# A search for double picks without gates, over 31 of 32 tiles, with 8 tiles gathered ahead of it

**Profile.** One profiled execution on the slowest core, in us unless ns is written; L12 is line 12 of the kernel. 1 busy time (PEld: TensorE's weight loads), 2 busy tenths in 40 slices (PEclk: granted clock), 3 DMA queues, 4 the chain that ended last, 5 costly groups with the idle time before them and its releaser, 6 DMA issues. The chain is left out here.

```text
span 428.2 us, 4956 instructions; the slowest of 8 cores (425.1 to 428.2 us)
## 1 busy us (share of the span) xinstructions
PE 312.9 (73%) x1975; PEld 142.3 (33%) x1975; DVE 206.1 (48%) x471; ACT 69.8 (16%) x181; POOL 58.2 (14%) x48
## 2 busy tenths in 40 slices
PE   4999999999978899855676519984667557455355
PEld 1344444444334654122233315561212112111123
DVE  4623000000552401030086299999799966867474
ACT  2531000000412300000030048500201110000011
POOL 2000000000000000000005001603034260362300
PEclk9999999999989658968596677995586875665668
DMA  8999999999999999999999999999999999999960
GB/s 214 330 332 347 331 343 339 340 332 347 334 347 331 336 335 340 335 330 347 344 328 334 336 343 344 338 344 338 340 341 347 337 341 341 347 338 346 336 250 31
DMA packets 16248, 139.55 MB, mean 326 GB/s; under 512 B 2125, under 2 KB 2509, under 8 KB 4313
## 3 DMA queue, kind: packets, MB, share of 16 engines
q1 hardware_dynamic: 10832, 75.77, 52.6%
q0 software_dynamic: 5056, 63.08, 42.8%
q10 hardware_dynamic: 336, 0.37, 0.4%
HBM read 142.99 MB, written 0.26 MB: 335 GB/s over the span
## 5 line engine op out<-in xcount | busy, mean ns | idle before, releaser
L417 POOL DMA_INDIRECT ring<-in_peer_uv,rows x30 | 46.9, 1562 | 327.9 <-DVE rows L1296 218.8
L828 PE MATMUL psum<-ring,hT 128*32 128x384 f32 x248 | 38.3, 703 | 32.7 <-DVE hT L1436 22.5
L1331 DVE SCALAR_TENSOR_TENSOR ring<-ring,keep,rows_sb 128x2048 f32<-128x2048 f32 x20 | 46.9, 2350 | 23.8 <-DMA ring<-in_peer_uv,rows 23.8
L723 PE MATMUL psum<-ring,qpT 128*32 128x256 f32 x256 | 24.9, 536 | 18.4 <-DMA ring<-in_w_pq 17.9
L810 PE MATMUL psum<-rows_sb,ckv 32*128 32x512 f32 x96 | 22.0, 1001 | 19.8 <-DVE ring L1344 19.2
L1165 DVE COPY qp<-psum 128x512 f32<-128x512 f32 x1 | 0.7, 691 | 71.3 <-PE psum L514 71.3
L497 PE MATMUL psum<-ring,hT 128*128 128x512 f32 x64 | 34.9, 626 | 0.0
L1344 DVE SCALAR_TENSOR_TENSOR ring<-ring,psum 128x2048 f32<-128x2048 f32 x15 | 34.3, 2288 | 0.9 <-PE psum L810 0.4
L489 PE MATMUL psum<-ring,hT 128*64 128x512 f32 x128 | 31.3, 633 | 0.0
L1331 DVE SCALAR_TENSOR_TENSOR ring<-ring,rows_sb 128x2048 f32<-128x2048 f32 x12 | 27.3, 2283 | 2.7 <-PE psum L800 2.7
L997 ACT ACTIVATE acted<-dot 128x1 f32<-128x1 f32 (+1 forms) x32 | 6.5, 203 | 124.8 <-DVE ring L1344 80.4
(11 more groups left out here) (271 smaller groups left out, 424.2 us busy)
## 6 DMA issues: line engine op xcount, KB each, us to landing
ring<-in_w_ch SPq DMA_DIRECT2D x16, 1024.0 KB, 22.0
ring<-in_w_wo SPq DMA_DIRECT2D x16, 1024.0 KB, 26.6
ring<-in_w_pq SPq DMA_DIRECT2D x16, 1024.0 KB, 32.7
ring<-in_w_b SPq DMA_DIRECT2D x8, 1024.0 KB, 20.1
ring<-in_w_kvq SPq DMA_DIRECT2D x8, 960.0 KB, 20.5
ring<-in_w_uq SPq DMA_DIRECT2D x3, 768.0 KB, 16.2
ring<-in_x_all SPq DMA_DIRECT2D x2, 1024.0 KB, 9.8
ring<-in_w_uk SPq DMA_DIRECT2D x2, 1024.0 KB, 13.7
```

Source lines behind the costliest of these rows:

```text
L417: pool.indirect_dma_start(o, None, source, bass.IndirectOffsetOnAxis(ap=index, axis=0), bounds_check=pieces * N_KEYS * N_KEYS - 1, oob_is_ ...
L723: last = mm(ps[batch][rows_of(j), 0:2 * D_HALF], h1T[:, k % J, (k // J) * T:(k // J + 1) * T], w[:, kk, j], start=k == 0, stop=k == KT - 1)
L828: mm(out_most[rows_of(j), :], mixing[:, g, :], v_part(g, j, 0, 3), start=False, stop=False)
L1331: ins = nc.vector.scalar_tensor_tensor(out=spare_slot if owner else slot("u", g), in0=slot("u", g), scalar=1.0 if g < KEPT else keep[:, g: ...
```

**Old kernel.**

| | before |
|---|---|
| device time, median of 3 | 428.91 us (428.67 to 432.35) |
| span of the profiled execution, slowest core | 428.2 us (all cores 425.1 to 428.2) |
| TensorE busy | 312.9 us, 73% |
| VectorE busy | 206.1 us, 48% |
| ScalarE busy | 69.8 us, 16% |
| GpSimd busy | 58.2 us, 14% |
| moved by the DMA queues | 139.55 MB, mean 326 GB/s |
| busy share of the DMA engines, 300 to 310 us | 0.97 |
| the same, 400 to 410, 410 to 420, 420 to 428 us | 1.00, 0.43, 0.10 |

**Reference program.**

```python
# peer_ffn, for each token: 8 heads x 16 picks among 128 x 128 experts
idx = i1 * N_KEYS + i2                     # (token, head, 16)
g = jax.nn.softmax(best_s, axis=-1)
u = expert_u[idx]                          # rows of 2048 float32
a = jax.nn.gelu(jnp.einsum('thkd,td->thk', u, xb), approximate=False)
w = g * a
return jnp.einsum('thk,thkd->td', w, expert_v[idx])
```

**Patch.** The table, the lookups and the partner's number stay, over tiles 1 to 31; the table holds no gates. Key one-hots are made by VectorE, four tiles at a time, in place of pairs of ScalarE activations. Four lookups share a PSUM bank. Tiles 0 to 7 are gathered whole and 8 to 31 with skips; tiles 1 to 21 are owners. Only tile 0 is weighed and mixed before the search ends. The partner's gate is fetched for each owner tile by one more matmul and one short VectorE operation. The buffers are laid out anew, with seven pairs of slots as before.

```diff
-KEPT, FIRST_OWNER, LAST_OWNER, PERIOD = 12, 8, 27, 3
-ENTRIES = tuple(range(FIRST_OWNER, TILES))
-OWNERS = tuple(g for g in ENTRIES if g < KEPT or g <= LAST_OWNER and (g - KEPT) % PERIOD < PERIOD - 1)
-UNSKIPPED_DOTS = 6
-LOOKUP_BANKS = 6
+KEPT, FIRST_OWNER, LAST_OWNER = 8, 1, 21
+OWNERS = tuple(range(FIRST_OWNER, LAST_OWNER + 1))
+GROUP = 4
+KEY1_GROUPS, KEY2_PLACES = 3, 8
+LOOKUP_BANKS = (3, 6, 7, 2)
...
+            def look_up(m):
+                pe.wait_ge(key1T_copied, m + 1)
+                if m >= len(LOOKUP_BANKS):
+                    pe.wait_ge(lookup_read, m - len(LOOKUP_BANKS) + 1)
+                for g in entries(m):
+                    last = mm(lookup(g), key1T[:, g - FIRST_OWNER, :], table, start=True, stop=True)
+                last.then_inc(looked_up, 1)
...
+            def spread_partners(i):
                 if i:
-                    pe.wait_ge(used["u"], OWNERS[i - 1] + 1)
+                    pe.wait_ge(shared, i)
+                if i % GROUP == 0:
+                    pe.wait_ge(token_rowsT_copied, i // GROUP + 1)
+                mm(partner_gates, token_rowsT[0:T, i, :], gate_table, start=True, stop=True
+                   ).then_inc(partner_gate_ready, 1)
                 for j in range(J):
...
-            for n in range(FIRST_BATCH, N_ENTRIES):
-                add_to_table(n)
-                if (n - FIRST_BATCH) % 4 == 3:
-                    mix_rows((n - FIRST_BATCH) // 4)
-            for g in range(SEARCH_DOTS, UNSKIPPED_DOTS - 1):
+            for g in range(FIRST_OWNER):
                 mix_rows(g)
+            for m in range(4, N_GROUPS):
+                add_to_table(m)
+                if m == 5:
+                    turn_key1(4)
...
+            turn_token_rows(0)
+            spread_partners(0)
+            for g in range(FIRST_OWNER, LATE[0]):
+                i = g - FIRST_OWNER
+                if i % GROUP == 0 and i // GROUP + 1 < OWNER_GROUPS:
+                    turn_token_rows(i // GROUP + 1)
+                if i + 1 < N_OWNERS:
+                    spread_partners(i + 1)
                 mix_rows(g)
...
+            def share(g):
+                i = OWNERS.index(g)
...
+                dve.wait_ge(partner_gate_ready, i + 1)
+                nc.vector.scalar_tensor_tensor(
+                    out=key_distance[:, 2 + i % 2, :], in0=iota, scalar=partner_f[:, 1, g:g + 1], in1=partner_gates,
+                    op0=ALU.is_equal, op1=ALU.mult, accum_out=partner_gate[:, g:g + 1]).then_inc(gate_picked, 1)
+                dve.wait_ge(weighed, g + 1)
+                dve.wait_ge(partner_h1_ready, i + 1)
                 nc.vector.scalar_tensor_tensor(
                     out=slot("u", g), in0=slot("u", g), scalar=1.0, in1=partner_h1, op0=ALU.mult, op1=ALU.mult,
+                    accum_out=dot[:, g, 1:2]).then_inc(shared, 1)
+            pick(0)
+            finish_gates(0)
+            for m in range(4):
+                one_hots(m)
+            for g in range(FIRST_OWNER):
+                weigh(g)
             pick(1)
+            for m in range(4, N_GROUPS):
+                one_hots(m)
+            finish_gates(1)
...
+            for m in range(N_GROUPS):
+                dve.wait_ge(looked_up, m + 1)
+                for g in entries(m):
+                    ins = nc.vector.scalar_tensor_tensor(out=key_distance[:, g % GROUP, :], in0=iota,
+                                                         scalar=key[:, 1, g:g + 1], in1=lookup(g), op0=ALU.is_equal,
+                                                         op1=ALU.mult, accum_out=id_sum[:, g:g + 1])
...
+            weigh(FIRST_OWNER)
+            for g in OWNERS:
+                share(g)
+                weigh(g + 1)
+                dve.wait_ge(mixing_ready, g + 1)
+                dve.wait_ge(partner_weighed, OWNERS.index(g) + 1)
+                stt(out=mixing[:, g, :], in0=token_hot[:, OWNERS.index(g), :], scalar=partner_weight[:, g:g + 1],
+                    in1=mixing[:, g, :], op0=ALU.mult, op1=ALU.add).then_inc(mixing_joined, 1)
+            for g in range(LAST_OWNER + 2, TILES):
                 weigh(g)
```

More of the change, by code:

```diff
@@ L64 @@
 RING = 15
+MID = 10368
 PAIRS = RING // 2
@@ L220, in reuse @@
             assert lo <= buffer.shape[1]
[L222 to L233, removed]
+        y, tap, square, ckv, krot, rope_a, cqn, cqT, ckvT, krT, qn, qrot, qrope_a, qnT, qrT, qp, qpT, prob, smx, pT, pTm, \
+            on, mixA, bsb, oc, mixC, conv_rms = reuse(
+                mid, (CT, T), (CT, T), (KV_RANK,), (3, KV_RANK), (3, D_ROPE), (D_ROPE,), (Q_RANK,), (QT, T), (KVT * L,), (L,),
+                (HPG, D_NOPE), (HPG, D_ROPE), (HPG, D_ROPE), (HPG, P), (HPG, P), (HPG * KV_RANK,), (KVT * HPG * P,),
+                (HPG * L,), (HPG, 4), (2 * HPG * P,), (HPG * P,), (HPG, D_V), (HPG, P), (CONV_DIM // J,), (CT, T), (CT, T),
+                (T,))
+        cqn, krT, qrT, pTm = cqn[0:T], krT[0:D_ROPE], qrT[0:D_ROPE], pTm[0:META]
         row_chunks, row_blocks = square[0:ROW_PARTS, :], ckv[0:ROW_PARTS, :, :].rearrange("p t n -> p (t n)")
@@ L240, in build @@
         pT, = reuse(pT, (2, HPG * P))
-        key1T_places += [pT[:, 0, :]]
         prob, = reuse(prob, (HPG, L))
+        ckvT, = reuse(ckvT, (KVT, L))
+        qpT, = reuse(qpT, (KVT, HPG * P))
+        expert_mid = mid[:, D:]
+        resid, h1, h1_alpha, spread, mixing, sc, sc2, pqT, cand = reuse(
+            hT, (W,), (W,), (W,), (J, P), (TILES, T), (2, N_KEYS), (2, N_KEYS), (2, P), (TOPK * TOPK,))
+        token_hot, = reuse(hT[:, 3 * W + J * P + TILES * T:], (N_OWNERS, T))
+        key1T, key1, key2, hot, cand2, pq, h1T, table = reuse(
+            expert_mid, (TILES - FIRST_OWNER, P), (KEY1_GROUPS, GROUP, N_KEYS), (KEY2_PLACES, N_KEYS), (2, TOPK, TOPK),
+            (TOPK * TOPK,), (2 * D_HALF,), (J, P), (N_KEYS,))
+        unused, token_rowsT = reuse(expert_mid, (D,), (N_OWNERS, P))
+        gate_table = h1T[0:T, 0, :]
+        key_distance, = reuse(own_h, (4, N_KEYS))
+        h1_rows = rows_sb[:, 0:D]
+        iota, mine = count[:, 0:N_KEYS], count[:, N_KEYS:N_KEYS + TILES]
         hT = hT[:, :].rearrange("p (k n) -> p k n", k=KT)
-        ckvT = ckvT[:, :].rearrange("p (m n) -> p m n", m=KVT)
-        qpT = qpT[:, :].rearrange("p (m n) -> p m n", m=KVT)
         psum = ctx.enter_context(nc.psum_tensor("psum", [P, 8 * 512], F32))
@@ L315, in slot, with entries, key1_at, lookup @@
             return ring[:, PLACE[kind, k] % RING, 0:width]
[L317 to L329, removed]
+        junk = expert_mid[:, 0:D]
+        def entries(m):
+            return range(max(FIRST_OWNER, m * GROUP), (m + 1) * GROUP)
+        def key1_at(g):
+            return key1[:, g // GROUP % KEY1_GROUPS, g % GROUP, :]
+        def lookup(g):
+            bank = LOOKUP_BANKS[g // GROUP % len(LOOKUP_BANKS)]
+            return ps[bank][:, g % GROUP * N_KEYS:(g % GROUP + 1) * N_KEYS]
+        partner_gates = ps[2][:, 0:P]
         def wait_landed(eng, kind, k):
@@ L394, in _ @@
                                   ).then_inc(blocks_made, 1)
[L396 to L411, removed]
+            nc.gpsimd.iota(count_i[:, 0:N_KEYS], [[1, N_KEYS]], base=0, channel_multiplier=0).then_inc(counted, 1)
+            nc.gpsimd.iota(count_i[:, N_KEYS:], [[P, TILES]], base=int(ID0), channel_multiplier=1).then_inc(counted, 1)
+            pool.wait_ge(counted, 2)
             nc.gpsimd.tensor_copy(count[:, :], count_i[:, :]).then_inc(count_ready, 1)
@@ L754, in _, with add_to_table, turn_key1 @@
             last.then_inc(h1_spread, 1)
[L755 to L773, removed]
+            def add_to_table(m):
+                pe.wait_ge(key1_made, m + 1)
+                for g in entries(m):
+                    pe.wait_ge(key2_made, g - FIRST_OWNER + 1)
+                    mm(ps[2][:, 0:N_KEYS], key1_at(g), key2[:, g % KEY2_PLACES, :], start=g == FIRST_OWNER,
+                       stop=g == TILES - 1).then_inc(tabled, 1)
+            def turn_key1(m):
+                if m >= 2:
+                    pe.wait_ge(key1T_copied, m - 1)
+                for g in entries(m):
+                    last = nc.tensor.transpose(ps[4 + m % 2][:, g % GROUP * P:(g % GROUP + 1) * P], key1_at(g), ident)
+                last.then_inc(key1_turned, 1)
+            def look_up(m):
+                pe.wait_ge(key1T_copied, m + 1)
+                if m >= len(LOOKUP_BANKS):
+                    pe.wait_ge(lookup_read, m - len(LOOKUP_BANKS) + 1)
+                for g in entries(m):
+                    last = mm(lookup(g), key1T[:, g - FIRST_OWNER, :], table, start=True, stop=True)
+                last.then_inc(looked_up, 1)
             for n in range(KT // 2 + 1, KT - 1):
@@ L777, in _ @@
             pe.wait_ge(h1_copied, J)
-            for n in range(FIRST_BATCH // 2):
-                add_to_table(n)
+            for m in range(3):
+                add_to_table(m)
+                turn_key1(m)
+            add_to_table(3)
             query(KT - 1)
@@ L782, in _ @@
             score_keys(1)
```

(230 more changed lines are left out.)

128 lines of the change are left out of this document (46 added, 82 removed).

**Estimate beforehand.** The prediction took row transfers by the DMA engines as the bound: 428.9 us, less 7.1 for fewer bytes, plus 10 for a gap, gives 431.8, stated as 431.5 us. The range was 425 to 437 us.

**Effect.** Run time went up by 2.3%.

The changed kernel took 439.52 us (median of four runs, 437.76 to 448.7), the kernel before 428.79 us on the same chip: 1.0233 times as long, 95% interval 1.0199 to 1.0266. Runs in which cores ran slower at a lower granted clock, here the one of 448.7 us, are left out of every ratio.

The account below looks back on a forecast made before the run.

Parts of the forecast that it names:

- The transfers bound the kernel, only fewer bytes or a gap move the end: Whole kernel before the change: row transfers keep the 16 DMA engines busy in every slice until the last 15 us.
- The row numbers are ready near 274 us, and the ninth gather goes near 287: End of search: row numbers near 274 us instead of 291; tile 8's gather waits for tile 1's mixing, near 287 us.
- The DMA engines stand idle for about 10 us: Between the eighth tile's landing near 279 us and tile 8's data from 288 us: a gap adding about 10 us.
- 7.1 us are gained by fewer bytes, 395 skips: Row gathers: pairs open to skipping rise from about 240 to 406, 395 skips estimated, 2.4 MB less, saving 7.1 us.
- Each owner costs VectorE 4.9 us, and the transfers stay the bound: Owner tiles, later: about 4.9 us of VectorE each, below a thinned tile's 5.4 us, so transfers remain the bound.
- The tail is kept: End of the kernel: the tail of 14 us stays as it was.
- A shorter chain to tile 1's release, a gap of 2 us and 424 us: After an earlier search end: shorter chain, gap 2 us, 424 us remain; faster by over 1% was given 0.14.

**Why the prediction was wrong.**

It forecast 431.5 us, in effect no change; measured were 439.5 us, 2.3% slower. The main cause of the measured outcome is a stretch without transfers. With only tile 0 mixed before the search ends, tiles 1 to 7 hold all seven pairs of slots; on the slowest core the DMA engines moved nothing from 280 to 289 us and stood idle 14.6 us in all, where the kernel before had them full. With tiles 1 and 2 mixed ahead of the search's end, ten tiles gathered whole instead of eight, and 21 owners kept, the idle time fell from 12.8 to 7.2 us (mean of the cores) and the ratio to the kernel before from 1.0278 to 1.0101.

- "The transfers bound the kernel, only fewer bytes or a gap move the end": right. With six owners less, and VectorE busy 16.5 instead of 29 us between 360 and 400, the kernel was not faster but 2.3 to 4.3 us slower, by the two ratios measured for the changed kernel.
- "The row numbers are ready near 274 us, and the ninth gather goes near 287": right; 273.0 and 287.85 us.
- "The DMA engines stand idle for about 10 us": this is the step that failed, by its size; it measured 14.6 us. The eight tiles' bytes ended about 277.5 us instead of 279, and the ninth gather's came in strength from 291.4 us, where 288 had been put (288 - 279 is 9, rounded up to 10). The prediction gave about 1 us from the gather's start to its data. It took 3.5 us: the gather instruction alone took 2.67, as it ran into a dot product on VectorE.
- "7.1 us are gained by fewer bytes, 395 skips": mis-sized, though less. The slowest core skipped 359 rows, and moved 2.16 MB less than itself before, 6.3 us at 343 GB/s. Part of such a saving is lost at the end: with all rows fetched the kernel took only 11 to 13 us more, against 17 at full price, and its DMA engines stood idle for 7.4 us from 410 us on, against 12.5 us with skips (mean of the cores).
- A term was missing: the restart after the gap ran at 320 GB/s for 26 us instead of 341, 1.6 us. From 300 to 320 us the eight cores moved 322 GB/s in the mean, against 341 before; seven of them were slower, one was not.
- "Each owner costs VectorE 4.9 us, and the transfers stay the bound": right; the dot products of successive owners started 4.9 us apart (280.28, 285.16, 290.17 us).
- "The tail is kept": right in that tile 29's awaited dot product stood 16.1 us ahead of the end both before and after; but from 410 us on the DMA engines of the slowest core were idle for 15.2 us, 2.2 us more than before, which faster full stretches (1.2 us) made up for in part.
- "A shorter chain to tile 1's release, a gap of 2 us and 424 us", its way to the other side: it did not come. The chain from the row numbers to the ninth gather took 15 us.

On the slowest core the sum is 14.4 - 6.3 + 1.6 = 9.7 us, against 10 - 7.1 = 2.9 predicted, and its span grew by 9.9 us; the two terms at the end, left out of this sum, nearly cancel. The range of 425 to 437 us left too little room above: the gap, the saving and the restart all missed to the same side, and the slowest core had more dry time (14.6 us) than the mean of the cores (12.9).

What stays open is why transfers restart slowly after the gap, and why the DMA engines stand idle longer at the end where rows are skipped.

**What to carry to other kernels.**

When transfers are the bound, ask at each long step that frees no buffer how many bytes are in flight and when they run out, and follow the chain from there to the first release, the issue of the next transfer included. Work moved off the search pays only if it doesn't put off the next release: one tile mixed ahead gained 0 to 2 us, since its dot product and its mixing stood ahead of the lookups on their engines and made the search 4.9 us longer. Bytes saved late do not buy back time in which nothing was moved.

**What the runs showed of the hardware that was not expected.**

The gather instruction on GpSimd takes 0.99 us or up to three times that, by what VectorE does. GpSimd's timeline and then VectorE's, both of the changed kernel:

```profile
292.64 2.90 POOL L403 DMA_INDIRECT big<-in_peer_uv,rows  x1 [2.12 <-PE psum L820]
...
306.66 0.99 POOL L403 DMA_INDIRECT big<-in_peer_uv,rows  x1 [1.26 <-PE psum L820]
```

```profile
287.37 2.29 DVE L1340 SCALAR_TENSOR_TENSOR big<-big,rows_sb 128x2048 f32<-128x2048 f32 x1
289.58 0.08 DVE L1340 DVE_READ_ACCUMULATOR big<-big,rows_sb 128x1 f32 x1
...
292.38 2.29 DVE L1340 SCALAR_TENSOR_TENSOR big<-big,rows_sb 128x2048 f32<-128x2048 f32 x1
...
304.89 2.29 DVE L1356 SCALAR_TENSOR_TENSOR big<-big,psum 128x2048 f32<-128x2048 f32 x1
```

The ninth gather starts at 287.85 us, within a first dot product (both inputs in SBUF), and ends 0.86 us after that one does: 287.85 + 2.67 = 290.52, against 287.37 + 2.29 = 289.66. The tenth does the same (292.64 + 2.90 = 295.54, against 292.38 + 2.29 = 294.67). The gather at 306.66 us starts within a second dot product, which has one input in PSUM, and takes 0.99 us. Of the 28 gathers from the ninth on, 14 start within a dot product of the first kind: 13 of them take 1.90 to 2.98 us and end 0.86 to 0.88 us after it; one, which starts 0.09 us behind its dot product, takes 1.00 us. The other 14 take 0.99 us each. So a gather waits out a dot product of the first kind that is under way, and this made the ninth 1.7 us longer. On core 5 of the same execution, where the ninth gather and a first dot product started together at 286.03 us and the gather took 0.99 us, its bytes flowed from about 287.5 us, 1.5 us after its start; on core 2 they did from 291.4 us, 3.5 us after it. The Trainium skill, "GPSIMD Engine Reference", section "Key points", says that GpSimd shares its SBUF interfaces with VectorE and contends with instructions that have two SBUF inputs; these rows agree.
